# Splitting an activation straight from the transposes' bank, and contracting the first unit block by block

**Profile.** One profiled execution on the slowest core, in us unless ns is written; L12 is line 12 of the kernel. 1 busy time (PEld: TensorE's weight loads), 2 busy tenths in 40 slices (PEclk: granted clock), 3 DMA queues, 4 the chain that ended last, 5 costly groups with the idle time before them and its releaser, 6 DMA issues.

```text
span 1245.7 us, 21662 instructions
## 1 busy us (share of the span) xinstructions
PE 1155.2 (93%) x8119; PEld 1043.1 (84%) x8119; DVE 559.4 (45%) x1149; ACT 582.8 (47%) x868; POOL 827.4 (66%) x290
## 2 busy tenths in 40 slices
PE   6899798999999876999999989999999998999996
PEld 2799687999996873989999959999998987999995
DVE  4359666766557886375322372224211234111113
ACT  0443525554542435354554515455777543554452
POOL 3567448988882730689888825656565765988884
PEclk9899989999998988999999998999999998999998
DMA  9788567999984350678655523444444553666661
GB/s 342 262 292 231 187 209 233 345 335 320 301 301 151 98 136 1 220 227 263 202 179 175 170 65 93 144 135 137 136 139 136 187 165 103 194 192 183 188 185 67
DMA packets 253193, 237.69 MB, mean 191 GB/s; under 512 B 18043, under 2 KB 216496, under 8 KB 253136
## 3 DMA queue, kind: packets, MB, share of 16 engines
q1 hardware_dynamic: 237312, 202.80, 52.6%
q10 hardware_dynamic: 14784, 31.98, 7.1%
q0 software_dynamic: 1040, 2.12, 0.5%
HBM read 235.83 MB, written 1.05 MB: 190 GB/s over the span
## 4 chain that ended last, share of the span: by engine, by line
PE 72%; DVE 8%; ACT 7%; POOL 5%; DMA 5%; issue 2%; SPq 0%; DVEq 0%; POOLq 0%; ACTq 0%
PE bank L1147 18%; PE bank L1148 18%; PE bank L1149 18%; POOL unit_lo L688 5%; ACT unit_hi L790 3%; DMA raw<-in_ev_w_in 2%; PE bank L1186 2%; PE bank L1172 2%; PE bank L1174 2%; PE bank L1218 2%; PE bank L1206 1%; DMA att<-in_ada_w 1%; PE bank L1208 1%; PE bank L1226 1%; PE bank L1327 1%
## 5 line engine op out<-in xcount | busy, mean ns | idle before, releaser
L688 POOL TENSOR_TENSOR unit_lo<-raw,unit_hi 128x2048 fp32r<-128x2048 f32 (+4 forms) x88 | 349.3, 3973 | 261.0 <-ACT unit_hi L790 260.9
L1147 PE MATMUL bank<-h_hi,unit_hi 128*128 128x256 f32 x1248 | 354.2, 284 | 0.3
L1148 PE MATMUL bank<-h_lo,unit_hi 128*128 128x256 f32 x1248 | 353.5, 283 | 0.0
L1149 PE MATMUL bank<-h_hi,unit_lo 128*128 128x256 f32 x1248 | 353.4, 283 | 0.0
L722 POOL TENSOR_TENSOR unit_lo<-raw,unit_hi 128x2048 fp32r<-128x2048 f32 (+1 forms) x70 | 257.2, 3675 | 70.5 <-ACT unit_hi L922 66.9
L1147 PEld LDWEIGHTS bank<-h_hi,unit_hi 128*128 128x128 f32 x1248 | 239.6, 192 | 5.0 <-issue 1.3
L1148 PEld LDWEIGHTS bank<-h_lo,unit_hi 128*128 128x128 f32 x1248 | 239.6, 192 | 2.7
L1149 PEld LDWEIGHTS bank<-h_hi,unit_lo 128*128 128x128 f32 x1248 | 239.6, 192 | 0.0
L790 ACT ACTIVATE unit_hi<-raw 128x2048 fp32r<-128x2048 f32 (+4 forms) x98 | 163.2, 1666 | 105.9 <-PE bank L1149 38.0
L725 POOL TENSOR_TENSOR down<-raw_down,down 128x1024 fp32r<-128x1024 f32 x70 | 176.2, 2517 | 0.0
L1862 DVE SCALAR_TENSOR_TENSOR work<-bank,cols,work 128x254 f32<-128x254 f32 (+1 forms) x176 | 72.7, 474 | 146.9 <-ACT work L909 146.9
(11 more groups left out here) (310 smaller groups left out, 2065.1 us busy)
## 6 DMA issues: line engine op xcount, KB each, us to landing
raw<-in_ffn_w_up SPq DMA_DIRECT2D x88, 512.0 KB, 5.2
raw<-in_w_in SPq DMA_DIRECT2D x60, 512.0 KB, 4.6
raw_down<-in_ffn_w_down SPq DMA_DIRECT2D x44, 512.0 KB, 4.9
raw<-in_w_up SPq DMA_DIRECT2D x64, 256.0 KB, 3.1
raw_down<-in_w_down SPq DMA_DIRECT2D x32, 512.0 KB, 3.5
raw<-in_ev_w_in SPq DMA_DIRECT2D x28, 512.0 KB, 5.3
ada<-in_ada_w ACTq DMA_DIRECT2D x13, 1024.0 KB, 7.8
att<-in_ada_w SPq DMA_DIRECT2D x12, 1024.0 KB, 7.7
```

Source lines behind the costliest of these rows:

```text
L688: nc.gpsimd.tensor_tensor(ul[g % 2][:, w], raw[g % 2][:, w], uh[g % 2][:, w].bitcast(F32), ALU.subtract).then_inc(lo_up, 1)
L1147: nc.tensor.matmul(o, sh, mh, start=first, stop=False)
L1148: nc.tensor.matmul(o, sh, ml, start=False, stop=False)
L1149: return nc.tensor.matmul(o, sl, mh, start=False, stop=last)
```

**Timings so far.**

- median of 3 runs: 1254.31 us (1252.47 to 1254.63)
- the profiled execution: 1247.78 us, its span 1245.7 us
- PE busy (TensorE matmuls): 1155.2 us, 93%
- DVE (VectorE) busy: 559.4 us, 45%
- ACT (ScalarE) busy: 582.8 us, 47%
- POOL (GpSimd) busy: 827.4 us, 66%
- chain that ended last: PE 72%, DVE 8%, ACT 7%, POOL 5%, DMA 5%
- mean granted TensorE clock: 0.965

**Task.**

```python
for l in range(DEPTH):                      # 2
    ...
    h = x * (1.0 + sc_m) + sh_m
    y = even_mixer(...) if l % 2 == 0 else odd_mixer(...)   # input projection, attention, conv or pool, output projection
    x = layer_norm(DN_ALPHA * x + (1.0 + g_m) * y, ln_mix_g[l], ln_mix_b[l])
    h = x * (1.0 + sc_f) + sh_f
    y = conv_ffn(h, ffn_w_up[l], ffn_conv_w[l], ffn_w_down[l])      # 1024 -> 2 x 2816 -> 1024
    x = layer_norm(DN_ALPHA * x + (1.0 + g_f) * y, ln_ffn_g[l], ln_ffn_b[l])
h = rmsnorm(x, norm_mix)                    # second block
proj = h @ w_in                             # q, k, v of three attentions, forget logits, gates
...
x = x + mixed @ w_out
h = rmsnorm(x, norm_mlp)
x = x + square(relu(h @ w_up)) @ w_down     # 1024 -> 4096 -> 1024
return rmsnorm(x, norm_final)
```

**Modification.** ScalarE writes all eight blocks of `h_hi` straight from the bank, one instruction per block, and signals each block. VectorE then reads the same bank and subtracts `h_hi` from the scaled value in one instruction; where there is a shift, the result goes to `h_full` and a second instruction adds the shift into `h_lo`. GpSimd has no part in it. The first unit is contracted with all its columns in step with the blocks, its low weights included except at entry 0, and then in a second pass with the low halves. At entry 4 the first unit is taken together with the first of q, k and v, at entry 5 with the second FFN unit. Three warm-up matmuls at entry 2 go. The three-pass form leaves the helpers `unit_cols`, `unit_rows` and `up`.

```diff
-            def h_low(n):
-
-                for q in (0, 2):
-                    pool.wait_ge(h_hi, 4 * n + q + 1)
-                    k = slice(2 * q, 2 * q + 2)
-                    nc.gpsimd.tensor_tensor(hl[:, k, :], hf[:, k, :], hh[:, k, :].bitcast(F32), ALU.subtract
-                                            ).then_inc(h_lo[0], 1)
...
             def h_high(n, columns, scale, shift):
 
                 evacuated(act, columns)
-                def whole(q):
+                for q in range(4):
                     o = full(act, ("ht", n, q))
                     for i in range(2):
                         kt = 2 * q + i
-                        dst, src = hf[:, kt, :], o[:, S * i:S * (i + 1)]
+                        dst, src = hh[:, kt, :], o[:, S * i:S * (i + 1)]
                         if shift is None:
                             ins = nc.scalar.activation(dst, src, ACT.Copy, scale=scale[:, kt:kt + 1])
                         else:
                             ins = nc.scalar.activation(dst, src, ACT.Identity, scale=scale[:, kt:kt + 1],
                                                        bias=shift[:, kt:kt + 1])
-                    ins.then_inc(free(("ht", n, q)), 1)
-
-                def high(q):
-                    evacuated(act, ("ht", n, q))
-                    k = slice(2 * q, 2 * q + 2)
-                    nc.scalar.activation(hh[:, k, :], hf[:, k, :], ACT.Copy).then_inc(h_hi, 1)
-
-                whole(1)
-                high(0)
-                high(1)
-                whole(3)
-                high(2)
-                high(3)
+                        ins.then_inc(h_hi, 1)
...
+            def h_low_ready(n, kt):
+
+                if n < 4:
+                    pe.wait_ge(h_lo, KD * n + kt + 1)
+                else:
+                    q = kt // 2
+                    b, k, _ = turns["ht", n, q]
+                    pe.wait_ge(bank_free[b], k + 1)
...
+            def first_units(n, gs, rows=False, low_last=False):
+
+                parts = []
+                for g in gs:
+                    o, w = unit_begin(g), units[g].get("n", UC)
+                    for i in range(TT if rows else w // P):
+                        parts.append((g, o[:, w * i:w * (i + 1)] if rows else o[:, S * i:S * (i + 1)], w, i))
+                if not low_last:
+                    for g in gs:
+                        pe.wait_ge(lo_up, g + 1)
+
+                def multiply(part, kt, weight, h, start=False, stop=False):
+                    g, o, w, i = part
+                    a = slot(g) + kt * w
+                    if rows:
+                        return nc.tensor.matmul(o, h[:, kt, P * i:P * (i + 1)], weight[g % 2][:, a:a + w], start=start, stop=stop)
+                    return nc.tensor.matmul(o, weight[g % 2][:, a + P * i:a + P * (i + 1)], h[:, kt, :], start=start, stop=stop)
+
+                def final(part, mm):
+                    g, _, w, i = part
+                    if i == (TT if rows else w // P) - 1:
+                        mm.then_inc(bank_full[4 + g % 2], 1)
+
+                def ends(part):
+                    return part[3] == (TT if rows else part[2] // P) - 1
+
+                for kt in range(KD):
+                    pe.wait_ge(h_hi, KD * n + kt + 1)
+                    for part in parts:
+                        multiply(part, kt, uh, hh, start=kt == 0 and part[3] == 0)
+                        if not low_last:
+                            multiply(part, kt, ul, hh)
+                for kt in range(KD):
+                    h_low_ready(n, kt)
+                    for part in parts:
+                        last = kt == KD - 1 and not low_last
+                        mm = multiply(part, kt, uh, hl, stop=last and ends(part))
+                        if last:
+                            final(part, mm)
+                if low_last:
+                    for g in gs:
+                        pe.wait_ge(lo_up, g + 1)
+                    for kt in range(KD):
+                        for part in parts:
+                            mm = multiply(part, kt, ul, hh, stop=kt == KD - 1 and ends(part))
+                            if kt == KD - 1:
+                                final(part, mm)
...
-                up(0, 0, ready=h_ready((1, 3, 5)[f]), high=h_high_ready((1, 3, 5)[f]))
-                up(0, 1)
+                if f < 2:
+                    first_units((1, 3)[f], [g0])
+                    up(0, 1)
+                else:
+                    first_units(5, [g0, g0 + 1])
                 downward(0, 0, True, False)
...
-            for g in G_QI:
-                unit_cols(g, hh, hl, ready=h_ready(0), high=h_high_ready(0))
+            first_units(0, G_QI[:1], low_last=True)
+            unit_cols(G_QI[1], hh, hl)
...
-            keep_warm(8)
+            keep_warm(5)
             transpose_rows(2, x, 3)
-            for g in G_Z:
-                unit_rows(g, hh, hl, ready=h_ready(2), high=h_high_ready(2))
+            first_units(2, G_Z[:1], rows=True)
+            for g in G_Z[1:]:
+                unit_rows(g, hh, hl)
...
-            unit_cols(G_F, hh, hl, blocks=(0,), ready=h_ready(4), high=h_high_ready(4))
+            first_units(4, [G_F, G_QKV[FOX][0]])
             for j, g in enumerate(G_QKV[FOX]):
+                if j == 0:
+                    continue
...
             def h_columns(n, scale, shift):
 
-                def whole(q):
+                for q in range(4):
+                    dve.wait_ge(h_hi, KD * n + 2 * q + 2)
                     o = full(dve, ("ht", n, q))
                     for i in range(2):
                         kt = 2 * q + i
-                        dst, src = hf[:, kt, :], o[:, S * i:S * (i + 1)]
-                        if shift is None:
-                            ins = V.tensor_scalar(dst, src, scale[:, kt:kt + 1], None, ALU.mult)
-                        else:
-                            ins = V.tensor_scalar(dst, src, scale[:, kt:kt + 1], shift[:, kt:kt + 1], ALU.mult, ALU.add)
+                        dst = hl[:, kt, :] if shift is None else hf[:, kt, :]
+                        ins = V.scalar_tensor_tensor(dst, o[:, S * i:S * (i + 1)], scale[:, kt:kt + 1], hh[:, kt, :].bitcast(F32),
+                                                     ALU.mult, ALU.subtract)
                         if i == 0:
                             link.mark(ins)
                     ins.then_inc(free(("ht", n, q)), 1)
-
-                def low(q):
-                    dve.wait_ge(h_hi, 4 * n + q + 1)
-                    k = slice(2 * q, 2 * q + 2)
-                    V.tensor_tensor(hl[:, k, :], hf[:, k, :], hh[:, k, :].bitcast(F32), ALU.subtract
-                                    ).then_inc(h_lo[q % 2], 1)
-
-                for q in (0, 2):
-                    whole(q)
-                for q in (0, 1, 2, 3) if n == 0 else (1, 3):
-                    low(q)
+                    evacuated(dve, ("ht", n, q))
+                    link.need(link.k)
+                    for i in range(2) if shift is not None else ():
+                        kt = 2 * q + i
+                        V.tensor_scalar(hl[:, kt, :], hf[:, kt, :], shift[:, kt:kt + 1], None, ALU.add).then_inc(h_lo, 1)
```

More of the change, by code:

```diff
@@ L388, in build @@
         row_ready, h_hi, x_scaled, x_ready = (sem(n) for n in ("row_ready", "h_hi", "x_scaled", "x_ready"))
-        h_lo = [sem("h_lo_even"), sem("h_lo_odd")]
+        h_lo = sem("h_lo")
         var_ready, rstd_ready = sem("var_ready"), sem("rstd_ready")
@@ L745, in _ @@
             power(0, mv[:, :, 1], 2, LN_EPS)
-            h_low(1)
             lo_unit(G_EO[-1] + 2)
@@ L749, in _ @@
             power(1, mv[:, :, 1], 2, LN_EPS)
-            h_low(2)
             lo_unit(G_Z[1])
@@ L761, in _ @@
             power(3, mv[:, :, 1], 2, LN_EPS)
-            h_low(3)
             lo_unit(G_OO[-1] + 2)
@@ L767, in _ @@
             power(5, ssq, 2, D * RMS_EPS)
-            h_low(4)
             for g in range(G_F + 2, G_WO[-1] + 2):
@@ L772, in _ @@
             lo_unit(G_WO[-1] + 2)
-            h_low(5)
             ffn(2)
@@ L1155, in unit_begin, with unit_cols @@
                 return bank[4 + g % 2]
-            def unit_cols(g, mh, ml, blocks=(0, P), ready=None, part=None, high=None):
+            def unit_cols(g, mh, ml, blocks=(0, P), ready=None, part=None):
                 o = bank[4 + g % 2] if part else unit_begin(g)
@@ L1168, in unit_cols @@
                         if ready and i == 0:
-                            pe.wait_ge(*(high or ready)(kt))
+                            pe.wait_ge(*ready(kt))
                         a = slice(slot(g) + kt * n + c, slot(g) + kt * n + c + P)
@@ L1172, in unit_cols @@
                             nc.tensor.matmul(o[:, 0:S], uh[s][:, a], mh[:, kt, :], start=kt == 0, stop=False)
-                            if not high:
-                                nc.tensor.matmul(o[:, 0:S], uh[s][:, a], ml[:, kt, :], start=False, stop=False)
```

(15 more changed lines are left out.)

**After the run.** Slower: a run takes 0.76% more time than it did.

| | before | after |
|---|---|---|
| median | 1253.39 us of 6 runs (1248.63 to 1254.81) | 1261.38 us of 6 runs (1259.66 to 1261.86) |
| ratio to before | | 1.0076, 95% interval 1.0053 to 1.0098 |
| the profiled execution | 1247.78 us, span 1245.7 us | 1261.86 us, span 1260.1 us |

The change made the kernel slower by 0.76%, about 8 us. The two profiled spans differ by 14.4 us, because the profiled execution of before is one of its fastest; so sizes are taken from the medians, and places from the profiles.

The account below looks back on a forecast made before the run. TensorE was taken to bound the kernel at six transposes of new activations, waiting for ScalarE and VectorE to split them. Gains of 7 us, cut to 5 for additions GpSimd may hold up, gave 1249.3 us, range 1244 to 1254.5.

Parts of the forecast that it names:

- 7 us of gains: Whole kernel: the sum of the savings forecast at the places where a new activation is transposed, before the cut to 5 us.
- additions that GpSimd may hold up: VectorE's additions from SBUF, held up by GpSimd's earlier weight splits; reason for cutting the gain from 7 to 5 us.
- the ways to slower: Additions beside GpSimd may take 2.6 us; two held at each of four entries give about 1258 us; slower by over 0.2%: 0.11.
- The instruction that the forecast named as running free: Comparison for the additions from SBUF beside GpSimd: 1,024 elements take 0.8 us elsewhere, while one of 384 takes 2.6 us.
- its own estimate of a round: First feed-forward: each quarter costs VectorE two reads of the bank and two additions, some 1.7 us.
- Entry 0, taken as hidden: 0: Even mixer's entry: any saving is hidden by later waits, so 0.
- entry 1 (1.5 forecast): First feed-forward: both halves keep pace with ScalarE, only VectorE's low halves are left; products end near 202.6 us, 1.5 us sooner.
- entry 2 (0.5): Odd mixer's entry: a gain of perhaps 0.5 us.
- entry 3 (1.5; additions held there as at entry 1): Second feed-forward: taken to be like the first, 1.5 us sooner.
- entry 4 (2): Fourth entry: 72 products packed without gaps, at a low clock first, gain 2 us.
- entry 5 (1.5): Last feed-forward: second block ends sooner, but block 0's activation, 2.0 us, is uncovered; gain 0.8 to 2.5 us, say 1.5.
- the forecast 0.51: First feed-forward: ScalarE's eight copies at 0.51 us each, 4.1 us, about as long as it spends already.

**Why the prediction was wrong.**

The forecast was 1249.3 us, faster by 4 to 5 us; measured were 1261.38 us against 1253.39 us.

**The main cause.** At each of six entries, numbered 0 to 5, a new activation is transposed and split into a high and a low half. GpSimd computed part of the low halves, and at entries 1 to 3 this share held its queue back until the transposes were done. The change took the share out, and with it the wait, so GpSimd now starts the next weight unit's subtraction, 4.5 us long, while VectorE prepares the rows for the transposes; the VectorE instructions that meet it there stand still until it ends. The normalisation took 5.65 us for 1.53 at entry 1 and 5.64 us for 1.53 at entry 2, an addition of 8 columns 4.49 us for 0.16 at entry 3. Shown by runs: the kernel before without GpSimd's share, VectorE doing it, took 1268.50 us (1.0113, 1.0082 to 1.0143); with a wait in its place, and no work, 1254.14 us (1.0003, 0.9977 to 1.0030); the changed kernel with three of these subtractions cut to 8 columns 1249.16 us (0.9985, 0.9958 to 1.0013), where the change as it is has 1.0076. Against the kernel before, each measured beside its own, that is 10 us less; in the profiles of the two the normalisation of entry 1 is 4.1 us shorter and what follows the transposes' start 5.8 us (table below), 9.9 us together. With GpSimd waiting at entries 1 to 3 until the rows were normalised the changed kernel took 1256.36 us, 5 us less; there the subtraction slid on to the shift additions, a pair of which took 2.24 us for 0.62.

**The step that failed.** The forecast summed 7 us of gains, cut them to 5 for additions that GpSimd may hold up, and put their full hold among the ways to slower, at 1258 us. The mechanism was seen, but only for the new instructions. It was not asked what else VectorE does in the stretch that GpSimd's earlier start reaches: the hold of its work ahead of the transposes stood at nothing, and measured 4.1 us at entries 1 and 2 each and 4.3 us at entry 3. TensorE's wait for the normalised rows went from 1.4 to 13.0 us. The instruction that the forecast named as running free, 1,024 elements in 0.8 us, is this very normalisation. The trace of before had the answer: GpSimd idle 4.28 us ahead of its low half at entry 1, just when VectorE normalised, and the next queue item a subtraction of 5.06 us.

The holds that were priced came otherwise: one pair of additions took 2.64 us at entry 1 and 2.69 us at entry 3, none was held at entry 2, and one took 4.16 us at entry 0. That 1258 us lies near the 1261.38 us measured is therefore luck, and it does not follow from its own terms: holds of 2.6 us for the some 0.4 us an addition has in its own estimate of a round, against 7 us of gains, give about 1256 us with one at each of four entries and about 1265 us with two.

**Entry 0, taken as hidden: 0.** GpSimd had no share there to lose, but VectorE's low halves, now four rounds in series, ran on into the second unit's subtraction. The last pair of shift additions took 4.16 us, and the first projection was evacuated 3.8 us later than before. What that costs in the end is open: with GpSimd waiting there too, until the low halves were done, the projection came 5 us sooner, but the kernel took 1254.56 us against 1256.36 us with waits at entries 1 to 3 alone, within the spread.

**The gains themselves.** They show in single profiles, smaller, and not clearly in the medians. TensorE's waits for ScalarE's high halves fell from 12.8 to 1.3 us, but 7.4 us of waits for VectorE's low halves took their place. Stretches from one entry's first transpose to the next one's, in one profile each, us; the last two columns are the changed kernel with GpSimd waiting at entries 1 to 3, and with three subtractions cut:

| stretch | before | after | waits at 1 to 3 | subtraction cut |
|---|---|---|---|---|
| entry 1 to 2 | 209.0 | 210.4 | 207.3 | 207.0 |
| entry 2 to 3 | 129.2 | 132.1 | 127.4 | 128.0 |
| entry 3 to 4 | 213.9 | 214.6 | 216.8 | 214.5 |
| entry 4 to 5 | 302.1 | 300.8 | 302.4 | 301.5 |
| entry 5 to the end | 198.6 | 195.7 | 196.9 | 196.8 |
| sum | 1052.8 | 1053.7 | 1050.7 | 1047.9 |

With the subtraction cut, 4.9 us are gained behind entry 1, against 7 forecast: 2.0 at entry 1 (1.5 forecast), 1.2 at entry 2 (0.5), none at entry 3 (1.5; additions held there as at entry 1), 0.6 at entry 4 (2), 1.8 at entry 5 (1.5). ScalarE's copy took 0.47 us, near the forecast 0.51, and a round of VectorE 1.45 us, near 1.7, where nothing held it. Differences of a microsecond or two between single profiles are within what one kernel's executions differ by (1246 to 1260 us for before). With three subtractions largely left out, even that kernel is not clearly faster than before (0.9985, 0.9958 to 1.0013).

**TensorE's clock.** It made two of the three holds dearer. At entry 1 the 16 transposes took 3.65 us at a granted clock of 0.50 after 5.50 us of idling, before 1.94 us at 1.00 after 1.39 us. At entry 3 they took 3.65 us after 4.26 us of idling, before 1.94 us. At entry 2, after 3.20 us of idling, they kept 1.00 and took 1.94 us, so the three warm-up matmuls that went there are not what cost the time. Granted clock over the 12 us from the first transpose of entries 1 and 3: 1.00 and 1.00 before, 0.85 and 0.76 after.

**What the profiles cannot tell.** From the first transpose of entry 0 to that of entry 1 the changed kernel took 13 us longer, in one profile each: 4.1 us are the normalisation and 3.3 us entry 0 (evacuated 3.8 us later after a start 0.5 us later). Another 3.7 us are a mask instruction of the attention in between, held for 4.02 us where it took 0.29. That hold also occurred in the kernel before without GpSimd's share (4.66 us), whose code is that of before up to there, and was absent from the profiled execution of before (0.29 us); the changed kernel with subtractions cut, the same as the changed one up to there, took 0.30 us. So it comes and goes with the timing, and is not put down to the change. Some 2 us of the 13 stay unexplained.

The Trainium skill, "SBUF — State Buffer", section "Who interferes with whom", says that VectorE and GpSimd share a pair of ports, which a VectorE instruction in a two-port mode, or one with two SBUF inputs, and a GpSimd instruction that reads SBUF take in turn for their whole length, so that the second fully blocks. The traces agree: the 8-column addition started 0.03 us behind a subtraction of 4.50 us and took 4.49 us, while VectorE's pair that reads PSUM and one SBUF tensor took 0.88 us at entry 0, begun beside a subtraction that ran to 39.45 us, and 0.87 us otherwise.

**What to carry to other kernels.**

Work that is taken off an engine may have been the wait that kept its next instruction out of the way: before it goes, read what follows in that engine's queue, when it can start, and what runs there on an engine that it can hold up. If the work has to go, keep its wait: a wait with no work gave back 13 to 14 us in the kernel before. Gating one victim is not enough when the long instruction only slides on to the next, as it did from the normalisation to the shift additions.

**What was not expected of the hardware.**

An instruction of 8 columns and 0.16 us was held for 4.49 us: what a hold cost here was set by what was left of GpSimd's instruction, not by the size of VectorE's. Nor was every VectorE instruction held: at entry 3 two that take the row statistics from SBUF took 0.75 us together, beside a subtraction that ran on to their end and past it (541.89 us). The mask instruction's hold shows that such meetings come and go with shifts of a few microseconds in otherwise equal code.
